# Three sets of expert weights in turn, the down product one expert back at the end of a step, sample rows first, last sums in PSUM

### What does this kernel compute?

```python
xp = layer_norm(ALPHA * xp + merged @ w_o, ln1_g, ln1_b)
# group = argmax(x @ w_group + b_group); two best of its 8 experts, softmax gates
def expert_block(args):                  # one expert of 32
    xb, e = args
    h = jax.nn.silu(xb @ e_gate[e]) * (xb @ e_up[e])      # 1024 -> 512
    return h @ e_down[e]                                  # 512 -> 1024
# out[token] = sum over its two experts of gate * expert row
xp = layer_norm(ALPHA * xp + out, ln2_g, ln2_b)
# the same for the 8 sample rows
```

### What was edited?

The experts' weights now cycle through three sets of buffers to the end; every third down matrix is read in four pieces, since its buffer is in four places. In a step the down product of the expert one back moves from behind the transposes of its hidden rows to the step's end. The projection, norm and router pass takes the sample tile first, with the two halves of its projection in two column groups of one PSUM bank. At the end TensorE forms the residual plus the weighted expert rows of the four prompt tiles in PSUM, by an identity and by diagonal matrices of the gates; the norm reads PSUM there, and VectorE adds the offset in GpSimd's place.

```diff
+        hmove = view(ZSo + 4160, 512)
...
+        dg = view(C0 + CAT["cos"][0], 2, NT, P)
...
-            return (t - 1) % Q if pas == 2 else t
+            return (t - 1) % Q if pas else t
...
-            def gate_load(e, q, done):
-                sp.wait_ge(s["gate_mm"], done + 3)
+            def gate_load(e, q):
+                sp.wait_ge(s["gate_mm"], e)
                 sp.dma_start(eg[q], one(wg, e)).then_inc(s[f"ew{q}g_in"], 16)
 
-            def up_load(e, q, done):
-                sp.wait_ge(s["up_mm"], done + 3)
+            def up_load(e, q):
+                sp.wait_ge(s["up_mm"], e)
                 sp.dma_start(eu[q], one(wu, e)).then_inc(s[f"ew{q}u_in"], 16)
 
-            def down_load(e, q, done):
-                sp.wait_ge(s["y_mm"], done + 3)
-                sp.dma_start(ed[q], one(wd, e)).then_inc(s[f"ew{q}d_in"], 16)
-
-            gate_load(3, 0, 0)
-            up_load(3, 0, 0)
-            gate_load(4, 1, 1)
-            down_load(3, 0, 0)
-            up_load(4, 1, 1)
-            gate_load(5, 0, 3)
-            down_load(4, 1, 1)
-            up_load(5, 0, 3)
-            with sp.Fori(0, NE // 2 - 3) as i:
-                for q in (1, 0):
-                    e = i * 2 + (7 - q)
-                    gate_load(e, q, e - 2)
-                    down_load(e - 1, 1 - q, e - 3)
-                    up_load(e, q, e - 2)
-            down_load(NE - 1, 0, NE - 3)
+            def down_load(e, q):
+                sp.wait_ge(s["y_mm"], e)
+                if q < 2:
+                    sp.dma_start(ed[q], one(wd, e)).then_inc(s[f"ew{q}d_in"], 16)
+                else:
+                    for k in range(FF // P):
+                        sp.dma_start(ed2[k], one(wd, e)[:, k, :]).then_inc(s["ew2d_in"], 16)
+
+            gate_load(3, 0)
+            up_load(3, 0)
+            with sp.Fori(0, NE // 3 - 1) as i:
+                for j in range(3):
+                    e = i * 3 + (4 + j)
+                    gate_load(e, (1 + j) % 3)
+                    up_load(e, (1 + j) % 3)
+                    down_load(e - 1, j)
+            gate_load(NE - 1, 1)
+            up_load(NE - 1, 1)
+            down_load(NE - 2, 0)
+            down_load(NE - 1, 1)
...
-            def logits(u):
-                pe.wait_ge(s["x1T_ready"], u + 1)
+            def logits(step):
+                u = tile_at(1, step)
...
-            for t in range(Q + 1):
-                if t < Q:
-                    n = rows(t)
-                    if t >= 2:
-                        pe.wait_ge(s["h_used"], t - 1)
-                    for h in range(2):
+            for step in range(Q + 1):
+                if step < Q:
+                    t = tile_at(1, step)
+                    if step >= 2:
+                        pe.wait_ge(s["h_used"], step - 1)
+                    if t == NT:
                         for c in range(KD):
-                            last = mm(bank(2 * (t % 2) + h, 512)[0:n, :], MG[:, c, t * P:t * P + n], wo[h][:, c, :], c == 0, c == KD - 1)
+                            for h in range(2):
+                                last = mm(bank(0, 512)[h * 64:h * 64 + B, :], MG[:, c, T:N], wo[h][:, c, :], c == 0, c == KD - 1)
+                    else:
+                        for h in range(2):
+                            for c in range(KD):
+                                last = mm(bank(2 * (step % 2) + h, 512), MG[:, c, t * P:t * P + P], wo[h][:, c, :], c == 0, c == KD - 1)
                     last.then_inc(s["h_made"], 1)
-                if t >= 1:
-
-                    u = t - 1
+                if step >= 1:
+                    u = tile_at(1, step - 1)
                     n = rows(u)
-                    pe.wait_ge(s["x_normed"], Q + u + 1)
-                    if u >= 1:
-                        pe.wait_ge(s["x1T_ready"], u)
+                    pe.wait_ge(s["x_normed"], Q + step)
+                    if step >= 2:
+                        pe.wait_ge(s["x1T_ready"], step - 1)
                     for c in range(KD):
                         last = turn(bank(4, KD, P)[:, c, 0:n], x1[0:n, u, c::KD])
                     last.then_inc(s["x1_turned"], 1)
-                if t >= 2:
-                    logits(t - 2)
+                if step >= 2:
+                    logits(step - 2)
...
-                down_step(e - 1, down_q, down_n)
                 up_step(gq, gn)
                 if not last:
                     rows_step(e + 1, 1 - q, n + q)
+                down_step(e - 1, down_q, down_n)
...
-            steady(1, 1, 0, 1, 0, 0, 0)
-            steady(2, 0, 1, 2, 0, 1, 0)
-            steady(3, 1, 1, 0, 1, 2, 0)
-            with pe.Fori(0, NE // 2 - 3) as i:
-                steady(i * 2 + 4, 0, i + 2, 1, i + 1, 0, i + 1)
-                steady(i * 2 + 5, 1, i + 2, 0, i + 2, 1, i + 1)
-            last_n = NE // 2 - 1
-            steady(NE - 2, 0, last_n, 1, last_n - 1, 0, last_n - 1)
-            steady(NE - 1, 1, last_n, 0, last_n, 1, last_n - 1, last=True)
+            with pe.Fori(0, (NE - 2) // 6) as i:
+                for j in range(1, 7):
+                    steady(i * 6 + j, j % 2, i * 3 + j // 2, j % 3, i * 2 + j // 3, (j - 1) % 3, i * 2 + (j - 1) // 3)
+            steady(NE - 1, 1, NE // 2 - 1, 1, NE // 3, 0, NE // 3, last=True)
             turn_h_step(NE - 1)
-            down_step(NE - 1, 0, last_n)
+            down_step(NE - 1, 1, NE // 3)
...
+            pe.wait_ge(s["route_step"], 4)
+            for t in range(NT):
+                for h in range(2):
+                    mm(bank(2 * t + h, 512), ident, x1[:, t, h * 512:h * 512 + 512], True, False)
+            for t in range(NT):
+                pe.wait_ge(s[f"tile{t}_in"], 32)
+                for h in range(2):
+                    for k in range(2):
+                        last = mm(bank(2 * t + h, 512), dg[:, k, t, :], yk[:, t, k, h * 512:h * 512 + 512], False, k == 1)
+                last.then_inc(s["table_made"], 1)
...
-                        act.activation(x[0:n, i, :], x[0:n, i, :], ACT.Identity, bias=nmr[0:n, i, :],
+                        src = bank(2 * i, D) if tail and i < NT else x[0:n, i, :]
+                        act.activation(x[0:n, i, :], src, ACT.Identity, bias=nmr[0:n, i, :],
...
+                        src = bank(2 * i, D) if tail and i < NT else x[0:n, i, :]
...
+                        if tail:
+                            v.drain()
+                            tt(x[0:n, i, :], x[0:n, i, :], gb[0:n, 1, :], ALU.add).then_inc(s["x_normed"], 1)
...
-                v.wait_ge(s["h_made"], t + 1)
-                stt(x1[0:n, t, :], x1[0:n, t, :], ALPHA, bank(2 * (t % 2), D)[0:n, :], ALU.mult, ALU.add).then_inc(s["h_used"], 1)
+                v.wait_ge(s["h_made"], at + 1)
+                if t == NT:
+                    v.tensor_copy(hmove[0:B, :], bank(0, 512)[64:64 + B, :])
+                    v.drain()
+                    stt(x1[0:B, NT, 512:D], x1[0:B, NT, 512:D], ALPHA, hmove[0:B, :], ALU.mult, ALU.add)
+                    stt(x1[0:B, NT, 0:512], x1[0:B, NT, 0:512], ALPHA, bank(0, 512)[0:B, :], ALU.mult, ALU.add).then_inc(s["h_used"], 1)
+                else:
+                    stt(x1[:, t, :], x1[:, t, :], ALPHA, bank(2 * (at % 2), D), ALU.mult, ALU.add).then_inc(s["h_used"], 1)
...
+                    ts(dg[:, k, t, :], ident, pgate[:, k, t, :], ALU.mult)
...
+            v.sem_inc(s["route_step"], 1)
+
             def expert_sum(t, at):
-                n = rows(t)
-                xt = x1[0:n, t, :]
-                if at == 0:
-                    v.wait_ge(s["ln2_in"], 32)
-                v.wait_ge(s[f"tile{t}_in"], 32)
+                if t < NT:
+                    v.wait_ge(s["table_made"], t + 2)
+                    return
+                v.wait_ge(s["ln2_in"], 32)
+                v.wait_ge(s[f"tile{NT}_in"], 32)
+                xt = x1[0:B, NT, :]
                 for k in range(2):
-                    stt(xt, yk[0:n, t, k, :], pgate[0:n, k, t, :], xt, ALU.mult, ALU.add)
+                    stt(xt, yk[0:B, NT, k, :], pgate[0:B, k, NT, :], xt, ALU.mult, ALU.add)
                     v.drain()
 
-            layer_norm(x1, 2, expert_sum, 1)
+            layer_norm(x1, 2, expert_sum, 1, tail=True)
...
-            offset(x1, 2)
```

More of the change, by code:

```diff
@@ L397, in build @@
         yk = view(Fo, T5, 2, D)
+        dg = view(C0 + CAT["cos"][0], 2, NT, P)
+        assert CAT["sin"][0] + CAT["sin"][1] >= CAT["cos"][0] + 2 * NT * P
         assert E2o + 2 * EW <= ZSo + SF * N
@@ L616, in _ @@
             sp.dma_start(eg[1], wg[1]).then_inc(s["ew1g_in"], 16)
-            for t in range(Q):
-                sp.wait_ge(s["x_normed"], Q + t + 1)
+            for step in range(Q):
+                t = tile_at(1, step)
+                sp.wait_ge(s["x_normed"], Q + step + 1)
                 sp.dma_start(X["x1"][t * P:t * P + rows(t), :], x1[0:rows(t), t, :]).then_inc(s["x1_spilled"], 16)
@@ L1090, in _ @@
             pe.wait_ge(s["out_in"], 80)
-            def logits(u):
```

(71 more changed lines are left out.)

### Where does the old version spend its time?

One profiled execution on the slowest core, in us unless ns is written; L12 is line 12 of the kernel. 1 busy time (PEld: TensorE's weight loads), 2 busy tenths in 40 slices (PEclk: granted clock), 3 DMA queues, 4 the chain that ended last, 5 costly groups with the idle time before them and its releaser, 6 DMA issues.

```text
span 1347.4 us, 21857 instructions
## 1 busy us (share of the span) xinstructions
PE 1120.7 (83%) x9267; PEld 779.1 (58%) x9267; DVE 442.2 (33%) x817; ACT 238.4 (18%) x413; POOL 113.5 (8%) x97
## 2 busy tenths in 40 slices
PE   7999989998989989998999827898878778777730
PEld 4888867777678878876864324444434434444410
DVE  5200013775647657333323262111111111111137
ACT  4000010244321111120101101212111111111101
POOL 0300000000000000000001101111111111111104
PEclk9999999999999999997999958999999999999975
DMA  9432242222221012164454056899999999999941
GB/s 326 134 123 78 68 142 79 63 71 70 55 59 47 27 50 59 26 212 149 169 211 176 32 219 275 365 426 424 424 426 425 423 428 425 425 426 424 414 193 63
DMA packets 48477, 290.82 MB, mean 216 GB/s; under 512 B 9491, under 2 KB 11605, under 8 KB 35594
## 3 DMA queue, kind: packets, MB, share of 16 engines
q1 hardware_dynamic: 43234, 281.41, 53.6%
q0 software_dynamic: 5184, 8.54, 1.7%
HBM read 274.98 MB, written 24.23 MB: 222 GB/s over the span
## 4 chain that ended last, share of the span: by engine, by line
PE 62%; DMA 24%; DVE 6%; ACT 3%; issue 2%; DVEq 2%; POOL 0%; POOLq 0%; SPq 0%; ACTq 0%
PE psum L692 60%; DMA arena<-in_e_up 22%; DVE arena L1477 3%; PE psum L697 2%; ACT arena L1234 2%; DVE arena L1480 2%; DMA arena<-in_p_abm 0%; DMA arena<-in_w_in 0%; DVEq L2099 0%; POOL arena L2112 0%; DVEq L2044 0%; DMA arena<-scratch_x,arena 0%; DMA arena<-in_w_mem_kv 0%; DVE arena L1495 0%; DVEq L1496 0%
## 5 line engine op out<-in xcount | busy, mean ns | idle before, releaser
L692 PE MATMUL psum<-arena 64*64 64x64 f32 (+8 forms) x8760 | 1054.9, 337 | 153.0 <-ACT arena L1234 36.3
L692 PEld LDWEIGHTS psum<-arena 64*64 64x64 f32 (+4 forms) x8760 | 725.3, 151 | 461.6 <-issue 159.4
L1477 DVE TENSOR_TENSOR arena<-arena,psum 128x256 f32<-128x256 f32 (+3 forms) x136 | 74.6, 549 | 504.1 <-PE psum L692 359.5
L1234 ACT ACTIVATE arena<-psum 128x512 f32<-128x512 f32 (+11 forms) x144 | 88.2, 635 | 807.8 <-PE psum L697 413.6
L1477 DVE TENSOR_TENSOR arena<-arena 128x1024 f32<-128x1024 f32 (+17 forms) x168 | 129.8, 784 | 32.6 <-PE psum L692 8.0
L697 PE MATMUL psum<-arena 128*128 128x128 f32 (+5 forms) x507 | 73.9, 279 | 21.3 <-DMA arena<-scratch_x,arena 7.1
L697 PEld LDWEIGHTS psum<-arena 128*128 128x128 f32 (+5 forms) x507 | 54.2, 145 | 53.4 <-issue 31.8
L2112 POOL TENSOR_TENSOR arena<-arena 128x1024 f32<-128x1024 f32 (+1 forms) x15 | 40.9, 2735 | 508.9 <-DVE arena L1477 508.9
L2157 POOL DMA_INDIRECT arena<-scratch_x,arena x32 | 34.0, 1063 | 414.8 <-DVE arena L2060 363.6
L1477 DVE TENSOR_TENSOR arena<-psum,arena 128x256 f32<-128x256 f32 (+4 forms) x85 | 47.1, 565 | 65.7 <-PE psum L692 61.5
L1480 DVE SCALAR_TENSOR_TENSOR arena<-arena 128x520 f32<-128x520 f32 (+7 forms) x72 | 47.1, 667 | 11.1 <-DMA arena<-scratch_ya 7.1
(11 more groups left out here) (111 smaller groups left out, 186.5 us busy)
## 6 DMA issues: line engine op xcount, KB each, us to landing
arena<-in_e_gate SPq DMA_DIRECT2D x32, 2048.0 KB, 26.0
arena<-in_e_up SPq DMA_DIRECT2D x32, 2048.0 KB, 26.5
arena<-in_e_down SPq DMA_DIRECT2D x31, 2048.0 KB, 26.0
arena<-in_w_in SPq DMA_DIRECT2D x46, 512.0 KB, 4.0
scratch_gates<-arena SPq DMA_DIRECT2D x24, 260.0 KB, 4.2
arena<-scratch_gates SPq DMA_DIRECT2D x8, 780.0 KB, 4.7
arena<-in_p_abm SPq DMA_DIRECT2D x8, 640.0 KB, 5.8
scratch_x<-arena SPq DMA_DIRECT2D x8, 512.0 KB
```

The lines of the kernel that those rows point to most:

```text
L692: return pe.matmul(out, a, b, start=start, stop=stop)
L1234: return act.activation(out, a, ACT.Copy)
L1477: return v.tensor_tensor(out, a, b, op)
```

### How fast was the old version?

| what | value |
|---|---|
| median of three runs | 1345.07 us (1344.41 to 1352.65) |
| profiled execution, own time | 1349.2 us |
| its span | 1347.4 us |
| TensorE (PE) busy | 1120.7 us, 83% |
| VectorE (DVE) busy | 442.2 us, 33% |
| GpSimd (POOL) busy | 113.5 us, 8% |
| loads of e_gate, e_up, e_down | 32, 32 and 31 of 2048 KB, and 4 of 512 KB |
| their median time from issue to landing | 26.0, 26.5, 26.0 us, and 10.2 us |
| mean granted clock of TensorE | 0.944 |

### What happened to the run time?

Run time went down by 1.4%.

The changed kernel took 1327.39 us (median of four runs, 1325.53 to 1332.82) against 1345.56 us before; the ratio is 0.986, interval 0.982 to 0.990. That is faster by 18 us, a little less than the 26 us of the prediction, and inside its range. The profiled execution after took 1326.04 us with a span of 1324.2 us, which makes the two spans differ by 23.2 us; some 3 us of that lie ahead of everything the change touches.

The account below looks back on a forecast made before the run. The expert weights' transfers were taken to set the pace; 6.9 + 6 - 1.5 + 5 + 9.5 = 26 us saved, from 1345 to about 1319 us, range 1309 to 1330.

Parts of the forecast that it names:

- The expert weights' transfers set the pace: Expert stage, 820 to 1286 us: weight transfers bound it, a steady stretch moving 425 GB/s at a DMA share of 1.01.
- The stage ahead of it shorter by 6.9 us: Sample rows' output projection: halves in separate column groups, so routing and the weights' stream start about 6.9 us earlier.
- Holes in the stream that a third set closes, 6 us: Weights' stream: a third set closes the four-microsecond fall to 153 GB/s and the thinning at the end, some 6 us.
- Nine down matrices in four pieces, 1.5 us lost: Weights' stream: nine more down matrices come in 4 KB rows, for which 1.5 us of loss is allowed.
- The way to the other side, half the rate: Nine four-piece loads at half the rate, 4.9 us each, would cost 44 us more: kernel at 1363 us.
- Less work behind the last transfer, 5 us: Stream's end: the last transfer becomes a down matrix, followed only by 3.68 us of matmuls, about 5 us saved.
- Tail, with the weighted additions off VectorE, 9.5 us: Kernel's end: weighted additions leave VectorE, so the last addition comes about 9.5 us earlier.
- the clock held: TensorE's work in the tail: times assume the clock holds; a halved clock there was put at about 8 us.

### Why was the prediction right, and where its steps were wrong?

The kernel took 1327.4 us where some 1319 had been predicted (1309 to 1330 us) and 1345.6 us before; the direction was right. The main cause of the gain is the tail: with the last weighted sums on TensorE and the offset on VectorE, and nothing else changed, the kernel took 1330.5 us in place of 1345.4 us, about 15 of the 18 us. The stage of projection, norm and router, with the sample rows first and their projection in two column groups, brings about 4 us more (1341.5 us alone). The third set of weights with the down product at a step's end brings nothing: 1344.7 us alone, ratio 1.000, interval 0.998 to 1.002. The three differences add up to 19.3 us, against 18.2 us measured for the whole. The steps of the prediction one by one:

- **The expert weights' transfers set the pace: right.** A steady stretch moved 425 GB/s before and 424 GB/s after, at a DMA share of 1.01 both times, and the stream of 89 matrices took 471.6 and 470.1 us.

- **The stage ahead of it shorter by 6.9 us: size off, 4 us.** The halves in two column groups save 6.86 us, as reckoned (8.72 against 15.58 us in the chain when done alone). The step that failed is that routing would start the whole 6.9 us earlier. I had looked at the projection and not at what the new order puts last: a full tile, whose transpose and the logits that follow took 1.97 and 6.69 us where the sample tile's took 1.04 and 4.63 us. Both ran at a granted clock of 0.50, the lower of its two levels, behind some 6 us in which TensorE had nothing to do; the same transposes of a full tile took 0.88 us earlier in the stage. From the first projection matmul to the start of the stream the stretch fell from 127.2 to 123.0 us; with the samples left last it fell to 121.5 us.

- **Holes in the stream that a third set closes, 6 us: size off, about 3.5 us** (1.5 us that the stream got shorter and 2 us that the pieces cost). The one hole, near 858 us, where 153 GB/s had been for four microseconds, closed. The other part was no hole: the share falls some 15 us before the last matrix lands, in both kernels, because the DMA engines finish apart: 16 packets are under way at once up to there, and then fewer and fewer. A third set didn't change that. With the gathered rows laid on other partitions eight packets and no longer 16 were under way for the stream's last 20 us or so, and it took 476.9 in place of 470.1 us: where the rows lie moves the slowest engine's end. Whether it explains all of the 15 us stays open, since no even order was run.

- **Nine down matrices in four pieces, 1.5 us lost: nearly right.** Twenty more of them cost 4.7 us in time and 4.2 us in the stream, so nine cost about 2 us. The 1.5 us were an allowance and no sum: the rate of 399 GB/s that stood beside them, against 425, comes to 2.9 us for nine matrices. The way to the other side, half the rate, had been priced at 4.9 us a matrix; it is 0.2 us.

- **Less work behind the last transfer, 5 us: wrong, 0.4 us.** The up product was thought to run behind the last transfer before, and only the down product after. I took the up matrix, the last weight that the chain of waits named, for the last transfer. It landed at 1286.1 us, but the last down matrix landed at 1290.9 us, just ahead of its product at 1291.3 us. So the up product already ran under a transfer, and only the last down product (3.68 us) followed it, before as after.

- **Tail, with the weighted additions off VectorE, 9.5 us: right in its mechanism, too small; 13.9 us.** A tile's turn on VectorE fell from 7.5 to 4.2 us, about as added up from the rows (4.4 us), and the clock held at 1.00 through the 21 us of TensorE's work or so, whose matmuls took 0.44 us each to the end. From the last product's end the last addition came after 35.5 us and no longer after 46.7 us, 11.2 us earlier; the remaining 2.7 us lie behind that addition, where the span ended 3.0 us later and no longer 5.7 us. For these the sum had no term. Before, the last addition was GpSimd's, and its closing drain ended 5.5 us behind it (1347.1 us), 2.8 us later than the last output had landed (1344.3 us); with the offset on VectorE that drain is over 28 us before the end, and the output's landing is what ends the span. All kernels run here whose offset is on GpSimd show the late drain, and none of those with it on VectorE. The rest, 11.2 us in place of 9.5, wasn't taken apart; nor were the sums on TensorE and the offset on VectorE run one without the other.

The 26 us thus held three terms that were too large, by some 5, 3 and 2.5 us, and one that was too small by 4.4 us; that the total came out within 8 us is in part luck, as they offset each other.

Before the change, a VectorE pair of additions beside GpSimd at work took 4.56 us where one without it took 2.58 us. The Trainium skill ("SBUF — State Buffer", section "SBUF: two separate sides") says that a VectorE instruction with two SBUF inputs and a GpSimd instruction that reads SBUF exclude each other; the trace agrees in direction, and GpSimd's instruction took 3.31 us there and 2.34 us at the very end, where VectorE had finished. With the offset on VectorE nothing ran on GpSimd any more while the tail's norms did.

### What carries over to other kernels?

Where one stream of loads is saturated, as here, ask what holes it has before adding buffers, for these closed a hole and gained nothing else. Ask for the time at which the last transfer lands (issue plus time to landing), not for the last transfer that the chain of waits names. What runs behind the last byte counts in full, and there it paid to spread a serial chain over idle engines. An engine that does the very last piece of work can end the kernel by its own closing drain: look at what the span waits for behind the last output. When a short tile is moved from the end to the front, price the long tile that is last instead.

### What was unexpected of the hardware?

- The DMA engines of one stream end far apart. The share fell from 1.0 some 15 us before the last landing, and to one half for 20 us when the first 32 rows of each gather and scatter lay in the first four of every eight partitions, although these rows are under 5% of the packets' time.
- Rows of 4 KB cost little: in the traces a 4 KB packet took 163 ns and a 16 KB packet 617 ns, 5% less per byte for the longer, and the kernel showed 0.2 us for each 2 MB matrix.
- With nine matrices allowed to be under way, a queue's single issue took 4 to 8 us at many places in the stream, in place of 0.33 us. It didn't move the end, since the stream had no gap.
- GpSimd's closing drain took 7.87 us and ended 5.5 us behind its last addition; with the addition on VectorE the span's end came 3.0 us behind it.
